# Encoder layer: weights and inputs loaded into the place of their low halves, in deeper rings, and split by VectorE

## What was changed

- The staging places are gone. A slice is loaded to where its low half will stand, in a ring of 17 places; the high halves have a ring of 9. The low half is written over the loaded slice. The blocks of x are loaded in the same way to the places of their low halves, all 8 with no place shared.
- VectorE, and not GpSimd, subtracts for slices 0 to 55 and for the last 15. GpSimd makes both halves of the 21 slices after slice 55: 8 once all items are normed, and one in each of the first 13 heads.
- The squares of the transposed x, their sum and its 8 transposes are gone. Each core also loads x by token rows (8 blocks of 128x1024, 4 MB in all, two places), and ScalarE squares a block with its sum in one instruction. Four of these come before the end of the 24 first slices, one on the boundary, the rest after.
- ScalarE issued the loads of the constants; SyncE's queue does now, between those of the steps k = 2 to 4.
- The items are taken in another order (queries second and third), and their steps are spread: 0, 1, 2, 4, 5, 6, 8, 10 in place of 0 to 7.

The diff, cut to its core (the functions that give the addresses of the halves are left out):

```diff
-RING = 9
+HI_RING, LO_RING = 9, 17
...
+RING_PAIRS, HT_PAIRS, KB_PAIRS, VB_PAIRS = (HI_RING + LO_RING) // 2, 4, 2, 2
+LO_ONLY = (LO_RING - HI_RING) // 2
+PAIRS = RING_PAIRS + HT_PAIRS + KB_PAIRS + VB_PAIRS
...
+EARLY = 8
+LATE = 30
...
+def by_pool(s):
+    return S_OUT <= s < S_OUT + PAIRS
+def split_count(s):
+    return sum(by_pool(q) == by_pool(s) for q in range(s + 1))
+ITEM_ORDER = (0, 6, 7, 1, 2, 3, 4, 5, 8, 9)
+SUM_STEP = (0, 1, 2, 4, 5, 6, 8, 10)
+SQUARE_STEP = 3
...
-        ring = alloc(ctx, "w_ring", [P, RING, 2, 512], F32R)
-        stage = alloc(ctx, "w_stage", [P, STAGES, 512])
+        hi_ring = alloc(ctx, "w_high", [P, HI_RING, 512], F32R)
+        with ExitStack() as st:
+            lo_ring_in = alloc(st, "w_loaded", [P, LO_RING, 512])
+        lo_ring = alloc(ctx, "w_low", [P, LO_RING, 512], F32R)
...
-            xst = alloc(st, "x_stage", [P, 2, SEQ])
-            xsq = alloc(st, "x_squares", [P, 2, SEQ])
-            xacc = alloc(st, "x_sum", [P, SEQ])
+            raw = alloc(st, "raw", [P, 8, 512])
+            xn = alloc(st, "x_rows", [P, 2, D_MODEL])
...
+            hT_in = alloc(st, "hT_loaded", [P, KT, 2 * SEQ + HD])
...
+        def high_free(eng, s):
+            if HI_RING <= s < S_OUT:
+                wait_used(eng, s - HI_RING)
+        def low_free(eng, s):
             n = s - S_OUT
-            if s < RING:
-                return
-            if n < RING:
-                wait_used(eng, s - RING)
-            elif n < RING_OUT:
+            if n < 0:
+                if s >= LO_RING:
+                    wait_used(eng, s - LO_RING)
...
+                wait_used(eng, s - PAIRS)
...
+        def item_sum_at(step):
+            return SUM_STEP.index(step) if step in SUM_STEP else None
         def item_at(step):
-            if 2 <= step < 10:
-                return step - 2
-            return {12: 8, 13: 9}.get(step)
+            return item_sum_at(step - 2) if step - 2 in SUM_STEP else {13: 8, 14: 9}.get(step)
+        def slices_of(step):
+            if step < KT - 2:
+                return range(3 * (KT + step + 2), 3 * (KT + step + 3))
+            return range(6 * KT + min(2 * (step - KT + 2), step - KT + 4),
+                         6 * KT + min(2 * (step - KT + 3), step - KT + 5, KT))
...
             def load_slice(s):
                 w, k, c0, n, _ = SLICES[s]
-                stage_free(sp, s)
-                sp.dma_start(staged(s), weights[w][0, k * P:(k + 1) * P, c0:c0 + n])\
-                    .then_inc(w_in_s[stage_slot(s)[0]], 16)
+                low_free(sp, s)
+                sp.dma_start(loaded(s), weights[w][0, k * P:(k + 1) * P, c0:c0 + n])\
+                    .then_inc(w_in_s[lo_cell(s)], 16)
+            def load_rows(m):
+                if m >= 2:
+                    sp.wait_ge(xn_sq, m - 1)
+                sp.dma_start(xn[:, m % 2, :], x_rows[m * P:(m + 1) * P, :]).then_inc(xn_in[m % 2], 16)
+            constants = [(ident[:, :], ident_c, ident_in), (relb, rel_bias, bias_in),
+                         (onehot_in[:, :], onehot_c, bias_in), (strip_s[:, :], mask_c, bias_in)]
+            constants += [(gains[:, i, :], g[0].partition_broadcast(P), tables_in)
+                          for i, g in enumerate((qn_a, kn_a, qn_b, kn_b))]
+            constants += [(cs[:, i], c.rearrange("(m p) d -> p m d", p=P), tables_in)
+                          for i, c in enumerate((cos_c, sin_c))]
             for k in range(KT):
-                if k >= 2:
-                    sp.wait_ge(x_lo, k)
-                    sp.wait_ge(x_sq, k - 1)
                 if k == 0:
                     for c in range(2):
-                        sp.dma_start(xst[:, 0, 512 * c:512 * c + 512], xT[0:P, 512 * c:512 * c + 512])\
+                        sp.dma_start(x_raw(0, 512 * c, 512 * c + 512), xT[0:P, 512 * c:512 * c + 512])\
                             .then_inc(x_first[c], 16)
                         if c == 0:
                             load_slice(0)
                 else:
-                    sp.dma_start(xst[:, k % 2, :], xT[k * P:(k + 1) * P, :]).then_inc(x_in[k % 2], 16)
+                    sp.dma_start(x_raw(k, 0, SEQ), xT[k * P:(k + 1) * P, :]).then_inc(x_in[k], 16)
                 for s in range(max(3 * k, 1), 3 * k + 3):
                     load_slice(s)
-            for s in range(3 * KT, S_OUT + RING):
+                if 2 <= k < 5:
+                    for dst, src, arrived in constants[4 * (k - 2):4 * (k - 1)]:
+                        sp.dma_start(dst, src).then_inc(arrived, 16)
+                if k == 5:
+                    load_rows(0)
+                if k >= 5:
+                    load_rows(k - 4)
+            for s in range(3 * KT, S_OUT):
                 load_slice(s)
-                if s == 5 * KT + 4:
+                if s % 3 == 2 and s // 3 - 4 < MT:
+                    load_rows(s // 3 - 4)
+                if s == 6 * KT:
                     sp.wait_ge(strip_add, 3)
                     sp.dma_start(strip_t.ap(), strip_s[:, :]).then_inc(strip_out, 16)
+            for s in range(S_OUT, S_OUT + EARLY):
+                load_slice(s)
...
+            gp.wait_ge(bias_in, 48)
+            gp.tensor_copy(onehot[:, :], onehot_in[:, :]).then_inc(onehot_set, 1)
+            gp.wait_ge(item_norm, N_ITEMS)
+            for s in range(S_OUT, S_OUT + EARLY):
+                split_slice(s)
...
-                if u in PREFETCH:
-                    split_slice(S_OUT + PREFETCH[u])
+                if EARLY + u < PAIRS:
+                    split_slice(S_OUT + EARLY + u)
...
-            for s in range(S_RAW, NS):
-                lo_slice(s)
...
-                w = SLICES[s][3]
-                stage_in(act, s)
-                slot_free(act, s)
-                act.activation(ring_slot(s)[:, 0, 0:w], staged(s), ACT.Copy).then_inc(w_hi, 1)
+                slice_in(act, s)
+                high_free(act, s)
+                act.activation(high(s), loaded(s), ACT.Copy).then_inc(w_hi, 1)
+            def square_rows(m):
+                act.wait_ge(xn_in[m % 2], 16 * (m // 2 + 1))
+                rows = xn[:, m % 2, :]
+                act.activation(rows, rows, ACT.Square, accum_out=msx[:, m:m + 1]).then_inc(xn_sq, 1)
...
+                if k >= SQUARE_STEP:
+                    square_rows(k - SQUARE_STEP)
+            for s in range(3 * KT, 3 * KT + 6):
...
+                for s in slices_of(step):
+                    hi_slice(s)
+                if KT + step < SQUARE_STEP + MT:
+                    square_rows(KT + step - SQUARE_STEP)
...
             def lo_slice(s):
-                w = SLICES[s][3]
-                dv.wait_ge(w_hi, hi_count(s))
-                slot = ring_slot(s)
-                dv.tensor_tensor(slot[:, 1, 0:w], staged(s), slot[:, 0, 0:w].bitcast(F32),
-                                 ALU.subtract).then_inc(w_lo_dve, 1)
+                dv.wait_ge(w_hi, split_count(s))
+                dv.tensor_tensor(low(s), loaded(s), high(s).bitcast(F32), ALU.subtract).then_inc(w_lo_dve, 1)
...
-                dv.wait_ge(x_sq, k + 1)
-                if k == 0:
-                    dv.tensor_copy(xacc[:, :], xsq[:, 0, :]).then_inc(x_add, 1)
-                else:
-                    dv.wait_ge(x_add, k)
-                    dv.tensor_tensor(xacc[:, :], xacc[:, :], xsq[:, k % 2, :], ALU.add).then_inc(x_add, 1)
+                for s in range(max(3 * k, 1), 3 * k + 3):
+                    lo_slice(s)
+                if k == 5:
+                    tables()
...
+                    bias_table()
+            for s in range(3 * KT, 3 * KT + 6):
+                lo_slice(s)
...
+            def row_stats(part, c0, c1):
+                dv.wait_ge(xn_sq, min(c1, MT))
+                if c1 > MT:
+                    link(dv.tensor_copy(msx[0:HD, MT:], msx[P - HD:, MT - 1:MT]))
+                link(dv.tensor_scalar(msx[:, c0:c1], msx[:, c0:c1], 1.0 / D_MODEL, EPS, ALU.mult, ALU.add))
+                dv.tensor_scalar(eps64[:, c0:c1], msx[:, c0:c1], HD * EPS, None, ALU.mult).then_inc(stat_sum, 1)
             for step in range(2 * KT):
+                if step == 0:
+                    row_stats(0, 0, 4)
                 if 2 <= step < 5:
                     strip_sum(step - 2)
-                if step < 8:
-                    item_sums(step)
-                if step == 1:
-                    dv.wait_ge(stat_ready, 1)
-                    dv.tensor_reduce(msx[:, 0:MT], STAT_BANKS, AX.X, ALU.add).then_inc(stat_read, 1)
-                    dv.wait_ge(stat_read, 1)
-                    dv.tensor_copy(msx[0:HD, MT:], msx[P - HD:, MT - 1:MT]).then_inc(stat_sum, 1)
-                    dv.wait_ge(stat_sum, 1)
-                    link(dv.tensor_scalar(msx, msx, 1.0 / D_MODEL, EPS, ALU.mult, ALU.add))
-                    dv.tensor_scalar(eps64, msx, HD * EPS, None, ALU.mult).then_inc(stat_sum, 1)
+                for s in slices_of(step):
+                    lo_slice(s)
+                if item_sum_at(step) is not None:
```

(157 more changed lines are left out.)

209 lines of the change are left out of this document (82 added, 127 removed).

## The program it belongs to

```python
h = rms_norm(x, ln_g)                        # mean over 1024
qa, ka, va, ga, qb, kb, vb, gb = split(h @ w_in)   # 4x512, 512, 128, 128, 512
# group A: 8 heads of 64, dilated windows (128,1), (512,4), (2048,16) with a T5 bias
ya = mixture_of_dilations(rms_norm(qa) * scale, rms_norm(ka), va, rel_bias)
# group B: 8 query heads on 2 key/value heads, axial RoPE, dense softmax
yb = gqa(rope(rms_norm(qb)) * scale, rope(rms_norm(kb)), vb)
y = concat(ya * silu(ga), yb * silu(gb))
x = x + y @ w_out
x = x + (p @ w_ple) * sigmoid(x @ w_pgate)
```

## Where the time went without the edit

| | |
|---|---|
| time, median of 3 runs | 236.0 us (234.97 to 236.7) |
| the profiled execution's own time | 235.0 us |
| its span, slowest core | 233.2 us |
| spans of the 8 cores | 226.1 to 233.2 us |
| PE (TensorE) busy | 198.3 us, 85% |
| VectorE busy | 165.2 us, 71% |
| ScalarE busy | 142.8 us, 61% |
| GpSimd busy | 137.5 us, 59% |
| of it, low halves of weights (line 557) | 63 in 94.1 us |
| DMA | 32.35 MB, mean 139 GB/s |
| fastest fortieth of the first 60 us | 288 GB/s |

### One profiled run, no edit

How to read it: one execution, slowest core, us unless ns; L and a number is a source line. 1 busy time by engine, 2 the same in 40 slices (tenths; PEclk the granted TensorE clock), 3 DMA queues, 4 the chain that set the end, 5 groups by cost and what they waited for, 6 DMA issues and landing times.

```text
span 233.2 us, 3164 instructions; the slowest of 8 cores (226.1 to 233.2 us)
## 1 busy us (share of the span) xinstructions
PE 198.3 (85%) x1069; PEld 165.1 (71%) x1069; DVE 165.2 (71%) x224; ACT 142.8 (61%) x265; POOL 137.5 (59%) x121
## 2 busy tenths in 40 slices
PE   6299996289449999999999649999998899989784
PEld 3277775168238988888868438888997899867583
DVE  4458443289975477887788982869888696499982
ACT  2486362476213687664999024848988698596830
POOL 0079949199920579985077944215586441489970
PEclk9679999859967999999999959999999999999999
DMA  3975678885530326666023461003999893019002
GB/s 53 288 254 180 180 206 217 248 241 156 169 93 1 77 72 196 182 184 160 24 80 101 122 188 50 3 0 51 276 266 182 158 317 121 0 27 302 33 5 85
DMA packets 24783, 32.35 MB, mean 139 GB/s; under 512 B 5744, under 2 KB 12528, under 8 KB 24768
## 3 DMA queue, kind: packets, MB, share of 16 engines
q1 hardware_dynamic: 20784, 31.31, 47.2%
q10 hardware_dynamic: 3984, 0.85, 2.1%
HBM read 31.58 MB, written 0.57 MB: 138 GB/s over the span
## 4 chain that ended last, share of the span: by engine, by line
PE 38%; POOL 18%; DMA 14%; DVE 12%; ACT 8%; issue 7%; SPq 1%; POOLq 1%; ACTq 0%; DVEq 0%
POOL w_ring L557 10%; PE ps L1104 9%; PE ps L1105 8%; PE ps L1106 8%; DMA x_stage<-xT_d 8%; DMA w_stage<-w_in_d 7%; PE ps L1281 3%; PE ps L1266 2%; DVE tab_k L867 2%; ACT w_ring L633 2%; PE ps L1208 2%; DVE tab_q L866 2%; POOL w_ring L565 1%; POOL ring_ht L557 1%; POOL OT L572 1%
## 5 line engine op out<-in xcount | busy, mean ns | idle before, releaser
L557 POOL TENSOR_TENSOR w_ring<-w_stage,w_ring 128x512 fp32r<-128x512 f32 (+1 forms) x63 | 94.1, 1523 | 54.7 <-ACT w_ring L633 54.6
L1104 PE MATMUL ps<-w_ring,hT 128*128 128x512 f32 (+1 forms) x171 | 64.7, 378 | 14.4 <-POOL w_ring L557 7.7
L1105 PE MATMUL ps<-w_ring,hT 128*128 128x512 f32 (+1 forms) x171 | 62.4, 365 | 0.0
L1106 PE MATMUL ps<-w_ring,hT 128*128 128x512 f32 (+1 forms) x171 | 62.3, 364 | 0.0
L1104 PEld LDWEIGHTS ps<-w_ring,hT 128*128 128x128 f32 x171 | 33.8, 198 | 22.0 <-issue 10.1
L633 ACT ACTIVATE w_ring<-w_stage 128x512 fp32r<-128x512 f32 (+1 forms) x65 | 35.9, 596 | 9.2 <-DMA w_stage<-w_in_d 8.9
L1106 PEld LDWEIGHTS ps<-w_ring,hT 128*128 128x128 f32 x171 | 33.5, 196 | 5.4
L1105 PEld LDWEIGHTS ps<-w_ring,hT 128*128 128x128 f32 x171 | 33.7, 197 | 4.5
L843 DVE SCALAR_TENSOR_TENSOR hT<-x_stage,small,hT 128x64 fp32r<-128x64 f32 (+2 forms) x17 | 15.9, 975 | 16.4 <-ACT hT L658 11.2
L1021 DVE TENSOR_TENSOR PT<-ps,PT 128x512 fp32r<-128x512 f32 (+1 forms) x32 | 18.4, 618 | 5.1 <-ACT PT L765 5.1
L765 ACT ACTIVATE PT<-ps 128x512 fp32r<-128x512 f32 (+1 forms) x32 | 15.8, 544 | 6.9 <-PE ps L1266 6.2
(11 more groups left out here) (182 smaller groups left out, 422.7 us busy)
## 6 DMA issues: line engine op xcount, KB each, us to landing
w_stage<-w_in_d SPq DMA_DIRECT2D x48, 256.0 KB, 4.5
x_stage<-xT_d SPq DMA_DIRECT2D x7, 512.0 KB, 9.1
w_stage<-w_out_d SPq DMA_DIRECT2D x12, 256.0 KB, 3.2
U<-strip_scratch SPq DMA_DIRECT2D x8, 216.0 KB, 5.7
w_stage<-w_pgate_d SPq DMA_DIRECT2D x6, 256.0 KB, 6.7
w_stage<-w_in_d SPq DMA_DIRECT2D x8, 128.0 KB, 2.3
U<-strip_scratch SPq DMA_DIRECT2D x8, 128.0 KB, 5.7
raw_vb<-w_pgate_d SPq DMA_DIRECT2D x4, 256.0 KB, 8.4
```

The lines of the kernel that those rows point to most:

```text
L557: gp.tensor_tensor(slot[:, 1, 0:w], staged(s), slot[:, 0, 0:w].bitcast(F32), ALU.subtract).then_inc(w_lo_pool, 1)
L1104: pe.matmul(dst, lhs[0], rhs[0], start=first, stop=False, skip_group_check=skip)
L1105: pe.matmul(dst, lhs[1], rhs[0], start=False, stop=False, skip_group_check=skip)
L1106: return pe.matmul(dst, lhs[0], rhs[1], start=False, stop=last, skip_group_check=skip)
```

## Measured

The kernel now needs 6.3% more time.

The changed kernel takes 250.84 us (median of 4 runs, 250.07 to 256.11) against 235.49 us before. The ratio is 1.0635, 95% interval 1.0566 to 1.0704: slower by 15 us.

A forecast was written before the change was run, and what follows sets the result against it. For the first 80 us it took loads waiting for places on GpSimd's low halves, not TensorE, as the bound. Terms of -12, +2, -4, -3 and +3 summed to -14, so 222 us, range 213 to 233.

The forecast's parts named there:

- the first stage: First 80 us: with more places the loads run ahead, so the stage ends at 68 us instead of 80, -12 us.
- the attention: In the attention GpSimd takes 13 split slices instead of 6, beside VectorE: +3 us.
- counter-case: First token rows load behind slice 17; at 200 GB/s loads take 74 us, VectorE delays stage two, end near 241 us.
- VectorE in stage two: VectorE takes over some 56 subtractions, about 31 us, and loses 12 us of sums; tight in stage two: +2 us.
- the key rotation: From 120 to 138 us VectorE no longer works beside a busy GpSimd, and items are spread: -4 us.
- The tail: At the kernel's end, where low halves on GpSimd set the pace, the change saves time: -3 us.

## Review

### Why the prediction was wrong

I forecast 222 us (213 to 233) and a gain of 14; it was a loss of 15. Two terms failed: the first stage, forecast at -12 us, came to +4.2, and the attention, forecast at +3, came to +13.9 up to its last sum.

**The main cause** of the loss is that the change loads slices 8 to 20 of the last 36 behind ten bias loads, while GpSimd's program wants slice 8 before it adds up the first attention output. GpSimd stood 23.0 us, and the stage from the first scores to the first sum took 30.8 us in place of 16.5 (median of cores). With only the loads of slices 8 to 16 moved ahead of the biases the kernel took 239.15 us in place of 250.84, and that stage 20.0 us. The prediction read "In the attention GpSimd takes 13 split slices instead of 6, beside VectorE: +3", a sum of instruction times on one engine. From the first to the last sum, where 11 of the 13 lie, they cost nothing: the cores took 38.7 us, before 39.0. The step that failed is that it did not ask where the data of the first of them is loaded: in an engine's program order, work that is not urgent and not ready stops all that is behind it.

**The first stage** was to end 12 us sooner; it ended 4.2 us later, with 149 GB/s from 20 to 40 us on the slowest core. The step that failed was to treat the loads as one volume at one rate (14.7 MB at 240 to 250 GB/s, in by 60 us). The volume was nearly right (12.4 MB and five blocks of 0.52 MB make 15.0, and the stretches of the slowest core add up to 14.4 MB by 62 us), but the rate was not held, and TensorE needs the pieces in order and its work after the last gap. ScalarE, at step 3, waits 21.4 us for token rows that are loaded behind the slices of step 5:

```profile
24.03 1.66 ACT L663 ACTIVATE w_high<-w_loaded 128x512 fp32r<-128x512 f32 x3
47.04 1.06 ACT L668 ACTIVATE x_rows<-x_rows 128x1024 f32<-128x1024 f32 x1 [21.36 <-DMA x_rows<-x_rows_d]
```

TensorE stood for 19.5 us of this, with about half of the stage done (69 of the 136 matmuls that come before the first eviction). Its granted clock was at the lower of its two levels (1.2 GHz) from 34.7 to 55.2 us, 0.66 on average from 40 to 62 us, so that it went on at the lower level at first. My counter-case named ScalarE's wait, but took a rate of 200 GB/s and later VectorE as its price, not the gap. Loading the first rows two steps sooner gave some 3 us alone; together with the order of the late slices it gave a kernel even with the one before (ratio 0.9962).

Under it lies a slow stretch while four loads run that each send one row of 64 gains to all 128 partitions. The kernel before has it too (153 GB/s in those microseconds against 265 in others), spread over more time. With rows and slices in the better order, and the gain loads left out as well, the first stage ended at 58.8 us, 6.2 sooner than in the kernel before and not 12, and the kernel took 226.85 us; its ratio to the kernel before is 0.9662, and 0.9962 with these loads, so that they are worth about 7 us. This is more than half of the gain that I expected. But the kernel before was not run without its gain loads, so how much of it belongs to the deep rings is not shown: with the loads in it, the best order of these runs only drew even. The rate itself was within reach: without them the slowest core moved 17.2 MB in 62 us, 277 GB/s.

**VectorE in stage two**, +2 for the added subtractions and -4 for the key rotation without GpSimd beside it, came to +2.5 and not -2. That the rotation gets faster was right. The same two steps of 128x512, before and after:

```profile
130.27 1.78 DVE L897 TENSOR_TENSOR rawKB<-rawKB,tab_k 128x512 f32<-128x512 f32 x1
132.08 1.64 DVE L898 TENSOR_TENSOR rawKB<-rawKB,tab_k 128x512 f32<-128x512 f32 x1
```

```profile
133.79 0.69 DVE L920 TENSOR_TENSOR rawKB<-rawKB,tab_k 128x512 f32<-128x512 f32 x1
134.51 0.69 DVE L921 TENSOR_TENSOR rawKB<-rawKB,tab_k 128x512 f32<-128x512 f32 x1
```

The six steps take 4.0 us and not 10.1. The Trainium skill, "SBUF — State Buffer", section "SBUF: two separate sides", has VectorE and GpSimd take turns at one pair of ports for whole instructions; the trace agrees, with 0.69 us here while GpSimd is idle and 1.64 to 1.78 us beside its subtractions. But the rotation began at 132.6 us and not at 127.0, behind the key tiles' norms in the order as before, and so it ended only 0.5 us sooner (slowest core of each). The subtractions took 0.69 us and not the 0.6 that I had. How much of the +2.5 is these, and how much the row loads that the queue waits with (23.9 us of waits for ScalarE's squares), was not tried.

**The tail**, forecast at -3, gave -4.2 (26.2 us from the last sum to the end against 30.3). VectorE does the late low halves in 0.69 to 0.82 us each where GpSimd took 1.5 to 1.7, and TensorE hardly waits any more: it is busy (the first number behind the length of a stretch) for all of 21 us, and before for 18.2. After, 222 to 243 us, and before, 203 to 224:

```profile
222.00:233.00 11.00, 11.00 (x52) 8.76 (x52) 8.75 (x15) 6.26 (x12) 1.57 (x2) 1.00 0.87 257
233.00:243.00 10.00, 10.00 (x62) 8.79 (x62) 6.32 (x11) 5.99 (x10) 0.00 (x0) 1.00 0.08 32
```

```profile
203.00:214.00 11.00, 10.25 (x47) 7.82 (x47) 9.94 (x11) 10.11 (x19) 9.54 (x7) 1.00 0.42 131
214.00:224.00 10.00, 8.00 (x41) 6.46 (x40) 10.00 (x8) 6.71 (x11) 10.00 (x7) 1.00 0.20 67
```

### What to carry to other kernels

When a change moves loads or work between queues, walk every engine's program past the point of the move and ask, for each wait, when its load is issued and what urgent work stands behind it. Adding up instruction times does not find this (forecast +3 us, measured +14.3 in the stage up to the first sum). A deep ring only helps as far as everything in its one queue keeps pace: one load of low urgency that an early instruction waits for, or a few slow small ones, undo it. And a volume over a rate tells when the last byte comes, not when the pieces come.

### What the runs showed of the hardware

Four loads that each send one row of 256 bytes to 128 partitions, 128 KB in all, slow a core's DMA: in the 9.4 us in which their packets run it moves 109 GB/s, where it otherwise moves 278. Leaving them out of an otherwise equal kernel took its ratio to the kernel before from 0.9962 to 0.9662, about 7 us of 234.5. Issued by ScalarE, in a queue of their own, the same loads left 158 GB/s over 11.3 us per core, where SyncE's queue had 106 over 8.8 in a kernel otherwise alike. The packets' size alone does not explain it: the 2048 packets of 128 bytes took 5.9 us at 195 GB/s, and a 256-byte packet is busy for 15 to 18 ns only. For small descriptors the Trainium skill ("DMA: Bandwidth & Descriptors", section "Why small descriptors are slow (HBM only)") gives an overhead of 27% at 256 bytes; what is seen here is far larger, so that overhead does not account for it. All packets of such a load read the same 256 bytes, but whether that is why they come so slowly was not tried. Nor was another form of the load, such as one row to one partition and a product with ones on TensorE.

The issue of a DMA is itself no fixed price. On SyncE's queue it took 0.3 to 0.4 us at the least and up to 7.4 us (cosines, from 21.2 us, when the DMA engines were busy 5 to 6% of the time from 24 to 28 us). Without the gain loads the sines still took 6.45 us to issue; what the time hangs on was not isolated.
